# Hybrid encoder block on eight cores: reordered own tiles, four filler banks in the retention, and a DMA transpose for every second outer tile

### What does this kernel compute?

```python
def _layer(x, ...):                       # x: (1, 16384, 1024) float32
    h = _rmsnorm(x, norm_g)
    rq, rk, rv, rg, aq, ak, av, ag, mr, ma = _split_columns(h @ w_in)   # 512 512 1024 1024 1024 256 256 1024 1024 1024
    ret = _group_norm(_bidir_retention(rq, rk * 128 ** -0.5, rv, ret_log_decay))   # 4 heads, dk 128, dv 256, chunks of 128
    y_r = (silu(rg) * ret) @ w_ret_o
    att = _window_attention(qk_norm(aq), qk_norm(ak), av, attn_sink)    # 16 query, 4 key heads, window 128
    y_a = (silu(ag) * att) @ w_attn_o
    return x + (sigmoid(mr) * y_r + sigmoid(ma) * y_a) @ w_out

def step(state, kv_c):                    # retention, one direction, chunk after chunk
    return state * chunk_decay + kv_c, state
# o = (q k^T * decay) v + (q * q_dec) state, forward plus backward
```

### What does the change do?

Three parts. In the state pass the outer tiles 25, 27, ..., 111 (44 of 112) are no longer transposed by TensorE and copied by ScalarE; SyncE issues a `dma_start_transpose` from the tile's buffer to one of four new buffers of 2 KB a partition. In the own tiles VectorE runs the update of the backward state before the mean square of a later tile, and its part of the decay tables one tile later. In the retention the fillers go round over four PSUM banks (0, 1, 6, 7) where they had two, the outputs have one pair of banks (4, 5) where they had two pairs, so each tile's outputs wait for the group norm of the tile before, and TensorE's second half of the state product of the next tile comes after the outputs of this one. The rest are waits that follow from these.

```diff
--- before.py
+++ after.py
@@ -169,6 +169,7 @@
     rstd = A(198.5625, 16, F32)
     ss2 = A(198.625, 16, F32)
     ctab = A(199, 8 * 512, F32, "p (n c) -> p n c", n=8)
+    xTl = [A(118 + 2 * j, 2048, BF16, "p (k t) -> p k t", k=8) for j in range(4)]
     sqs = A(203, 2048, BF16)
     E1 = A(110, 2048, F32, "p (t h) -> p t h", h=4)
     ksb = [A(205 + j, 1024, BF16, "p (h t) -> p h t", h=4) for j in range(2)]
@@ -178,6 +179,20 @@
 
     d_small, d_ctab, d_cmask, d_cvec = sem("d_small"), sem("d_ctab"), sem("d_cmask"), sem("d_cvec")
     d_oblk, d_ident, d_ones, d_wk, d_wkv = sem("d_oblk"), sem("d_ident"), sem("d_ones"), sem("d_wk"), sem("d_wkv")
+    XT0 = 25
+
+    def by_dma(t):
+
+        return t >= XT0 and t % 2 == 1
+
+    def n_made(t):
+
+        return t if t <= XT0 else XT0 + (t - XT0) // 2
+
+    def made_tile(m):
+        return m if m < XT0 else XT0 + 1 + 2 * (m - XT0)
+
+    d_xtl = [sem("d_xtl%d" % j) for j in range(4)]
     d_xr = [sem("d_xr%d" % j) for j in range(8)]
     v_lg, v_vec, a_exp, v_w, v_wkg = sem("v_lg"), sem("v_vec"), sem("a_exp"), sem("v_w"), sem("v_wkg")
     v_jz, a_jt, v_jt = sem("v_jz"), sem("a_jt"), sem("v_jt")
@@ -236,6 +251,12 @@
         e.dma_start(out=cmask, in_=cmask_d).then_inc(d_cmask, 16)
         e.dma_start(out=cvec, in_=cvec_d).then_inc(d_cvec, 16)
         e.dma_start(out=oblk, in_=const_d[:, cidx["oblk"] * 128:(cidx["oblk"] + 1) * 128]).then_inc(d_oblk, 16)
+        for t in range(XT0, NO, 2):
+            m = (t - XT0) // 2
+            e.wait_ge(d_xr[t % 8], 16 * (t // 8 + 1))
+            if m >= 4:
+                e.wait_ge(t_k, t - 7)
+            e.dma_start_transpose(out=xTl[m % 4], in_=xr[t % RX]).then_inc(d_xtl[m % 4], 16)
 
     def pool_state(e):
         def load_x(s):
@@ -277,10 +298,12 @@
         for s in range(1, LEAD):
             square(s)
         for t in range(NO):
-            e.wait_ge(t_tp, t + 1)
-            if t >= 3:
-                e.wait_ge(t_k, t - 2)
-            e.activation(out=xT[t % 3], in_=tpb[t % 2], func=AF.Copy).then_inc(a_xt, 1)
+            if not by_dma(t):
+                m = n_made(t)
+                e.wait_ge(t_tp, m + 1)
+                if m >= 3:
+                    e.wait_ge(t_k, made_tile(m - 3) + 1)
+                e.activation(out=xT[m % 3], in_=tpb[m % 2], func=AF.Copy).then_inc(a_xt, 1)
             if t + LEAD < NO:
                 square(t + LEAD)
             elif t + LEAD < NO + 3:
@@ -377,7 +400,7 @@
     def own_transposes(e, q):
         e.wait_ge(v_hn, q + 1)
         if q < 2:
-            e.wait_ge(a_xt, NO)
+            e.wait_ge(a_xt, n_made(NO))
         else:
             e.wait_ge(a_ht, q - 1)
         for k in range(8):
@@ -387,12 +410,13 @@
     def pe_state(e):
         e.wait_ge(d_ident, 16)
         for t in range(STEPS):
-            if t < NO:
+            if t < NO and not by_dma(t):
+                m = n_made(t)
                 e.wait_ge(a_sq, t + 1)
-                if t >= 2:
-                    e.wait_ge(a_xt, t - 1)
+                if m >= 2:
+                    e.wait_ge(a_xt, m - 1)
                 for k in range(8):
-                    o = e.transpose(out=tpb[t % 2][:, k, :], in_=xr[t % RX][:, 128 * k:128 * (k + 1)], identity=ident)
+                    o = e.transpose(out=tpb[m % 2][:, k, :], in_=xr[t % RX][:, 128 * k:128 * (k + 1)], identity=ident)
                 o.then_inc(t_tp, 1)
             u = t - JLAG
             if u >= 0:
@@ -408,13 +432,19 @@
                 o.then_inc(t_j, 1)
             if 1 <= t <= NO:
                 s = t - 1
-                e.wait_ge(a_xt, s + 1)
+                if by_dma(s):
+                    m = (s - XT0) // 2
+                    e.wait_ge(d_xtl[m % 4], 16 * (m // 4 + 1))
+                    xTs = xTl[m % 4]
+                else:
+                    e.wait_ge(a_xt, n_made(s) + 1)
+                    xTs = xT[n_made(s) % 3]
                 if s == 0:
                     e.wait_ge(v_wkg, 1)
                 if s >= 2:
                     e.wait_ge(v_kp, s - 1)
                 for k in range(8):
-                    o = e.matmul(banks[PS_K[s % 2]], lhsT=xT[s % 3][:, k, :], rhs=w_kg[:, k, :],
+                    o = e.matmul(banks[PS_K[s % 2]], lhsT=xTs[:, k, :], rhs=w_kg[:, k, :],
                                  start=(k == 0), stop=(k == 7))
                 o.then_inc(t_k, 1)
             if t in (NO + 3, NO + 5, NO + 7):
@@ -524,11 +554,11 @@
                 second_values(q - 1)
             if q + 2 < NI:
                 own_normalise(e, q + 2)
+            update(q - 3)
             if q + 3 < NI:
                 own_mean_square(e, q + 3)
-            update(q - 3)
-            if 6 <= q < 10:
-                h = q - 6
+            if 7 <= q < 11:
+                h = q - 7
                 e.wait_ge(a_td, h + 1)
                 e.tensor_tensor(out=tD[0], in0=tD[0], in1=ctab[:, 6, :], op=ALU.mult)
                 e.tensor_tensor(out=tD[1], in0=tD[1], in1=ctab[:, 7, :], op=ALU.mult).then_inc(v_tm, 1)
@@ -648,7 +678,8 @@
     rs = A(47.75, 16, F32)
     nmr = A(47.8125, 16, F32)
     PS_SC, PS_KV = 2, 3
-    PS_O = [[4, 5], [6, 7]]
+    PS_O = [4, 5]
+    PS_R = [0, 1, 6, 7]
     d_wro = sem("d_wro")
     t_kq, a_kq, t_q, a_q, v_q = sem("t_kq"), sem("a_kq"), sem("t_q"), sem("a_q"), sem("v_q")
     a_pf, p_kf, t_kv, t_sc, v_su, v_at = sem("a_pf"), sem("p_kf"), sem("t_kv"), sem("t_sc"), sem("v_su"), sem("v_at")
@@ -697,7 +728,7 @@
     r_place = {g: u for u, g in enumerate(r_order)}
 
     def r_bank(g):
-        return r_place[g] % 2
+        return PS_R[r_place[g] % 4]
 
     def r_seq(kind, i):
 
@@ -705,10 +736,17 @@
 
     def r_free(e, g):
 
-        if r_place[g] < 2:
+        u = r_place[g]
+        if u < 2:
             e.wait_ge(a_ht, NI)
-            return
-        kind, i = r_order[r_place[g] - 2]
+        elif u < 4:
+            e.wait_ge(v_bsu, LAST)
+        else:
+            r_read(e, r_order[u - 4])
+
+    def r_read(e, g):
+
+        kind, i = g
         if kind == "kt":
             e.wait_ge(a_kq, r_seq(kind, i) + 1)
         elif kind == "z":
@@ -719,6 +757,10 @@
             e.wait_ge(v_rg, i + 1)
         else:
             e.wait_ge(a_ro, i + 1)
+
+    def r_last(e, bank):
+
+        r_read(e, [g for g in r_order if r_bank(g) == bank][-1])
 
     def pe_ret(e):
         def kv(n, half):
@@ -751,12 +793,10 @@
             e.wait_ge(v_q, 2 * (n // 2) + 2)
             if n == 0:
                 e.wait_ge(a_bpb, NOWN)
-            if n == 1:
-                e.wait_ge(v_bsu, LAST)
-            if n >= 2:
-                e.wait_ge(a_tn, n - 1)
+            if n >= 1:
+                e.wait_ge(a_tn, n)
             for h in range(4):
-                bank = banks[PS_O[n % 2][h // 2]][:, 256 * (h % 2):256 * (h % 2 + 1)]
+                bank = banks[PS_O[h // 2]][:, 256 * (h % 2):256 * (h % 2 + 1)]
                 vsl = slice(256 * h, 256 * (h + 1))
                 e.matmul(bank, lhsT=ATb[n % 2][:, h, :], rhs=v_tok[:, n, vsl], start=True, stop=False)
                 e.matmul(bank, lhsT=qfT[n // 2 % 2][:, h, n % 2, :], rhs=Pfb[n % 2][:, vsl], start=False, stop=False)
@@ -778,9 +818,9 @@
                     pe_ret_out(e, g[1], banks[r_bank(g)])
                 else:
                     pe_ret_filler(e, g)
+            outputs(i)
             if i + 1 < NOWN:
                 kv(i + 1, 1)
-            outputs(i)
             for g in FB[i]:
                 if g[0] == "ro":
                     r_free(e, g)
@@ -878,7 +918,7 @@
                 e.wait_ge(t_z, n)
             for h in range(4):
                 o = e.activation(out=tn[:, 256 * h:256 * (h + 1)],
-                                 in_=banks[PS_O[n % 2][h // 2]][:, 256 * (h % 2):256 * (h % 2 + 1)],
+                                 in_=banks[PS_O[h // 2]][:, 256 * (h % 2):256 * (h % 2 + 1)],
                                  func=AF.Identity, scale=rs[:, h:h + 1], bias=nmr[:, h:h + 1])
             o.then_inc(a_tn, 1)
 
@@ -954,7 +994,7 @@
             for h in range(4):
                 e.wait_ge(t_o, 4 * n + (h | 1) + 1)
                 e.bn_stats(out=st[:, h, :],
-                           in_=banks[PS_O[n % 2][h // 2]][:, 256 * (h % 2):256 * (h % 2 + 1)]).then_inc(v_st, 1)
+                           in_=banks[PS_O[h // 2]][:, 256 * (h % 2):256 * (h % 2 + 1)]).then_inc(v_st, 1)
             if n >= 1:
                 e.wait_ge(v_nmr, n)
             for h in range(4):
@@ -1143,7 +1183,7 @@
     def filler_free(e, g):
 
         if place[g] < 2:
-            e.wait_ge(a_tn, NOWN)
+            r_last(e, PS_G[place[g]])
             return
         kind, i = order[place[g] - 2]
         if kind == "q":
@@ -1200,8 +1240,9 @@
                     e.wait_ge(v_su, 2 * LAST)
                 elif s == 2:
                     pe_ret_filler(e, ("z", LAST))
-                    e.wait_ge(a_z, NOWN)
-                    e.wait_ge(a_ro, 24)
+                    r_last(e, 0)
+                elif s == 3:
```

(3 more changed lines are left out.)

### Where does the old version spend its time?

The page is one execution under the profiler, slowest core; times in us unless marked ns, Lnnn a source line. Parts: engine busy times, 40 slices in busy tenths (PEclk is TensorE's granted clock), DMA queues, the critical chain, the costliest instruction groups (busy, mean ns, idle before and its releaser), DMA issues.

```text
span 1358.1 us, 23338 instructions; the slowest of 8 cores (1352.5 to 1358.1 us)
## 1 busy us (share of the span) xinstructions
PE 1210.0 (89%) x7548; PEld 612.8 (45%) x7548; DVE 719.3 (53%) x1512; ACT 650.4 (48%) x976; POOL 301.1 (22%) x331
## 2 busy tenths in 40 slices
PE   0999999999999997797678888996988989999998
PEld 0555555555555453345445444442434444444443
DVE  4355555555555743445565453454467656576433
ACT  3855555555555254454445555442565554555300
POOL 2211111111100021112122121423134425343110
PEclk9999999999999998898999999999899999999999
DMA  9984444455550145105000027430030000003156
GB/s 185 156 134 63 63 63 63 63 74 70 74 75 6 47 91 112 47 16 78 2 1 1 1 40 126 68 61 0 1 63 1 1 1 1 1 1 63 62 184 250
DMA packets 37189, 81.88 MB, mean 60 GB/s; under 512 B 3408, under 2 KB 6736, under 8 KB 37072
## 3 DMA queue, kind: packets, MB, share of 16 engines
q0 software_dynamic: 29008, 52.50, 26.2%
q1 hardware_dynamic: 8064, 27.89, 6.1%
HBM read 124.48 MB, written 8.39 MB: 98 GB/s over the span
## 4 chain that ended last, share of the span: by engine, by line
PE 75%; DVE 9%; issue 6%; ACT 6%; DMA 2%; POOL 2%; DVEq 0%; ACTq 0%; POOLq 0%
PE ps_all L417 14%; PE ps_all L406 13%; PE ps_all L1173 4%; PE ps_all L1651 4%; PE ps_all L1361 4%; PE ps_all L593 4%; PE ps_all L1396 4%; PE ps_all L1387 4%; PE ps_all L395 4%; PE ps_all L835 3%; PE ps_all L821 3%; PE ps_all L1378 3%; PE ps_all L1208 2%; PE ps_all L813 2%; DMA arena<-x 2%
## 5 line engine op out<-in xcount | busy, mean ns | idle before, releaser
L417 PE MATMUL ps_all<-arena 128*128 128x512 bf16 x896 | 213.3, 381 | 8.8 <-ACT arena L283 8.8
L406 PE MATMUL ps_all<-arena 128*128 128x512 bf16 x896 | 210.9, 379 | 0.0
L283 ACT ACTIVATE arena<-ps_all 128x1024 bf16<-128x1024 bf16 x112 | 114.7, 1024 | 188.9 <-PE ps_all L395 188.0
L349 DVE TENSOR_TENSOR arena<-ps_all,arena 128x512 bf16<-128x512 f32 x112 | 77.4, 691 | 193.7 <-PE ps_all L417 193.7
L417 PEld LDWEIGHTS ps_all<-arena 128*128 128x128 bf16 x896 | 87.6, 98 | 113.6 <-issue 10.7
L246 POOL DMA_DIRECT2D arena<-x x112 | 59.4, 533 | 335.8 <-ACT arena L264 333.2
L264 ACT ACTIVATE arena<-arena 128x1024 bf16<-128x1024 bf16 x112 | 117.6, 1050 | 9.2 <-DMA arena<-x 9.1
L406 PEld LDWEIGHTS ps_all<-arena 128*128 128x128 bf16 x896 | 83.2, 98 | 80.9 <-issue 0.2
L1419 ACT ACTIVATE arena<-ps_all 128x1024 bf16<-128x1024 f32 x96 | 97.6, 1021 | 28.6 <-PE ps_all L1332 28.4
L593 PE MATMUL ps_all<-arena 128*128 128x512 bf16 x384 | 96.4, 406 | 3.1 <-ACT arena L449 3.1
L395 PE MATMUL ps_all<-arena 128*128 128x128 bf16 x896 | 69.3, 221 | 21.7 <-ACT arena L264 21.7
(11 more groups left out here) (166 smaller groups left out, 1839.2 us busy)
## 6 DMA issues: line engine op xcount, KB each, us to landing
arena<-x POOLq DMA_DIRECT2D x112, 256.0 KB, 9.1
arena<-x SPq DMA_DIRECT2D x34, 512.0 KB, 4.5
arena<-w_in POOLq DMA_DIRECT2D x4, 2048.0 KB, 17.5
out<-arena SPq DMA_DIRECT2D x16, 512.0 KB, 3.5
arena<-w_in POOLq DMA_DIRECT2D x3, 1024.0 KB, 12.7
arena<-w_in POOLq DMA_DIRECT2D x1, 3072.0 KB, 26.2
arena<-w_in POOLq DMA_DIRECT2D x8, 256.0 KB, 10.2
arena<-w_ret_o POOLq DMA_DIRECT2D x1, 2048.0 KB, 19.4
```

The costliest lines, as they stand in the source:

```text
L283: e.activation(out=xT[t % 3], in_=tpb[t % 2], func=AF.Copy).then_inc(a_xt, 1)
L406: o = e.matmul(banks[PS_J[u % 3]], lhsT=xr[s % RX][:, 128 * b:128 * (b + 1)], rhs=kp[s % RK], start=(j == 0), stop=(j == 7))
L417: o = e.matmul(banks[PS_K[s % 2]], lhsT=xT[s % 3][:, k, :], rhs=w_kg[:, k, :], start=(k == 0), stop=(k == 7))
```

### What were the times without the change?

| | |
|---|---|
| time, median of 3 runs | 1361.29 us (lowest 1359.88) |
| the profiled execution | 1359.63 us, span 1358.1 us (slowest core; the cores 1352.5 to 1358.1 us) |
| busy over the span | PE 1210.0 us (89%), DVE 719.3 (53%), ACT 650.4 (48%), POOL 301.1 (22%) |
| 28 to 463 us, state pass | PE busy 430.42 of 435.00 us, granted clock 1.00, DMA share 0.51 |
| 530 to 548, 548 to 562 us, own tiles | PE busy 10.90 of 18.00 and 9.29 of 14.00 us, clock 0.81 and 0.75 |
| 562 to 613 us, own tiles | PE busy 13.30 of 14, 12.45 of 14, 12.60 of 14, 9.00 of 9 us, clock 0.88, then 1.00 |
| 640 to 830 us, retention | PE busy 150.87 of 190.00 us, clock 0.99 |
| issue to landing | x to the arena: 256 KB from GpSimd's queue 9.1 us, 512 KB from SyncE's queue 4.5 us |

### What did the forecast say?

The prediction took TensorE to bound the kernel in the state pass. State pass 20, own tiles 17 and retention 12 gave 49 us off 1361, or 1312; 3 us allowed for late transfers made 1315, range 1297 to 1341 us.

### What happened to the run time?

Change in run time: -5.5%.

The changed kernel takes 1284.66 us (median; before 1360.59 us measured beside it), a ratio of 0.9445, 95% interval 0.9423 to 0.9466: 76 us gone, where 46 were forecast. Some executions of either kernel ran slower on one die; the ratios use the others alone, and where such runs spoil a median the time is given as the ratio times 1360.5 us.

The account below looks back on a forecast made before the run.

Parts of the forecast that it names:

- the direction: Whole kernel: faster by over 2%, chance 0.78; within 2%, 0.12; slower by over 2%, 0.10.
- an allowance that was not needed: State pass and first own tiles: 3 us added for transposes that come late and own loads queued behind them.
- The retention, forecast 12 us: Retention: filler banks and later state product cut TensorE's waits, outputs wait for the group norm; 12 us net.
- several like them: Retention: gate and query evictions, 14.0 us, called the largest of several similar waits; the others given no size.
- The fear of the new wait: Retention: with one pair of banks, outputs wait for the group norm before them; included in 12 us net.
- a joint claim of the prediction: Retention: four filler banks and the later state product together attack 8.4 us and 14.0 us of waits.
- The state pass, forecast 20 us: State pass: 44 tiles spared a 0.45 us hold by transposes, 20 us, if each transposed tile arrives in time.
- a risk at 400 us: First own tiles: their loads, now queued behind the transposes, may come late; part of the 3 us allowed.
- The own tiles, forecast 17 us: Own tiles: update before mean square and less waiting for decay tables cut TensorE's waits; 17 us, some as clock.
- The rival: State pass: a transpose holds its queue longer than two steps, at 10 us each; 1433 us; slower by over 2%: 0.10.

### Why was the prediction wrong: the direction and the state pass held, the retention was sized at less than half?

The main cause of the measured 76 us: three stages that follow each other, each bound by TensorE's own work and waits, became shorter independently. The largest gain is the retention's, where four PSUM banks instead of two for the fillers (the matrix products placed between the steps of a tile) took away 30 us of small waits. With the retention part alone undone the kernel took 0.9643 of the time before, against 0.9445 with it (27 us); without the DMA transposes 0.9614 (23 us); with VectorE's old order in the own tiles 0.9606 (22 us). In sum that is 72 of the 76 us.

The forecast was 1315 us and the kernel took 1284.66. Of the 30 us between them some 16 lie in the retention, 5 in the own tiles, 3 at the start of the kernel, and 3 are an allowance that was not needed; the rest, about 3 us, is not put down to a stage.

**The retention, forecast 12 us, measured 27 to 28: the step that failed.** The prediction counted 8.4 us of waits for the state product and 14.0 us for the two longest waits of fillers for their banks, called the rest "several like them", and gave 12 us of it as net, for the outputs of a tile would now wait for the group norm of the tile before. Two errors lie in it, both of size:

- The sum was not made. In the retention with two filler banks the nine lines of fillers' waits add up to 30.2 us in 32 places, none longer than 1.7 us. The waits of the whole stage were 44.3 us in 49 places on core 0; with the change they are 21.6 us in 21 places, 16.1 us of them the new wait for the group norm. So 30.2 us of fillers' waits and 9.1 us of the state product's (10.4 to 1.3) went, and 16.1 us came. The fear of the new wait was right, but it was set against 22 us of gross gain where there were 39.
- The busy time was put at no change. In the same stretch TensorE's busy time also fell, from 178.3 to 173.6 us on core 0, at nearly the same clock (0.98 and 0.97); with the retention part alone undone, where the trace holds the same 1193 matmuls as with it, it was 177.7 us. The rest of the 27.6 us that the stage lost on core 0 is idle time, 45.0 us before (223.3 - 178.3) and 22.1 after (195.7 - 173.6). The likely reason is the tail of a matmul group: a group of eight matmuls of 512 columns lasts 1.89 us to its modelled end, but in a chain without waits the next group starts after 1.73 us, so that each wait lays bare 0.16 us more. With 28 places fewer, an estimate is 28 x 0.16 = 4.5 us, against the 4.7. It rests on modelled ends, no run tried it by itself, and between the cores of the changed kernel the busy time of the stretch differs by 2 us (172.2 to 174.2). The Trainium skill, "TensorE: Matmul & The Clock Gate", section "Single matmul latency", gives a single matmul a constant of about 166 ns beyond its columns at the full clock; the 0.16 us of this trace is of that size.

Which of the two changes in the retention did it was a joint claim of the prediction, and half of it was wrong. With four filler banks and the state product's second half in its old place, the stage took 197.2 us instead of 195.7; with the new place and the old banks (two for the fillers, two pairs for the outputs) it took 221.4 instead of 223.4, and the whole kernel 1312 us, as with neither. So the banks are worth 26 us of the stretch and the place 1.5 to 2. The 10.5 us wait of the state product looked like a cost of its own. It was not: with four banks TensorE came to the outputs ahead of the group norm whichever of the two stood first, and the idle time stood before the one or before the other (13.0 + 4.8 us with the state product first, 1.3 + 16.1 us with it last, core 0); with two banks, TensorE saved 8.2 us there and waited longer at fillers behind it, so that only 1.5 us of idle time went in the stage.

**The state pass, forecast 20 us: right.** Here TensorE bounds the kernel, and every second tile is spared its transposes. The price was read as the time by which eight transposes hold back the next matmul, 0.45 us from one start to the next, and not as their 0.61 us in the group's row. Without the DMA transposes the pass was 19.7 us longer; 44 x 0.45 = 19.8. That a transposed tile would arrive in time also held: a transpose landed after 5.0 us (median), with two steps, 7.35 us, for each. Single ones took up to 15.7 us on core 0, and TensorE still had no wait for one, as they are issued eight steps, some 29 us, ahead of their use. The loads of the first own tiles, now issued behind the transposes, made ScalarE wait 3.4 us in two places, but TensorE's first projection came no later behind the last accumulation (3.7 us, as before). The allowance of 3 us was not needed.

**A term that the sum did not have: 3 us at the start.** The prediction saw that the loads of the first own tiles would stand behind the transposes on SyncE's queue, and counted this as a risk at 400 us. In the trace there is a gain at 20 us: three loads of 512 KB are no longer issued beside those of the first outer tiles, and the first key product starts 3.2 us earlier. Without the DMA transposes it started at 32.5 us again. Only together with the transposes was this move made, so the link to the loads is read from the traces (ScalarE waits 5.7 instead of 10.2 us for outer tiles in the first 40 us) and not shown by a run of its own.

**The own tiles, forecast 17 us, measured 22.** The mechanism held: the backward state product waited 21.9 us for VectorE's copy behind the state update, and the update before the mean square takes most of that away. (The 34.5 us that the mean square waited for ScalarE were those from 530 us on; over the whole stage it was 51.5 us in 14 places. The sum does not use them.) With only the decay tables put back, 5 us of the stage returned; the update alone thus brings 17. Against the kernel with both put back, the stage has on core 0 14 us less idle time, and 7 us less busy time for the same matmuls, as the clock granted in it rose from 0.92 to 0.98. The prediction named both the waits and the clock, but gave 17 us for the two together without a size for either.

**The rival, a transpose that holds its queue for longer than two steps,** did not come about. It would have made the kernel slower, 1433 us. From 200 to 400 us 27 transposes landed with a median of 3.9 us, one every two steps.

### What carries over to other kernels?

When an in-order engine waits in many small places for the same resource, add up every line of its waits in the stage before sizing a change (here 30.2 us in nine lines, where the two longest show 14.0); then set the new wait that the change brings against that whole sum. Look at the busy time too: here it fell by 4 to 5 us with the waits. A wait that stands just ahead of another is not worth its own length: move or remove it and see whether the next one grows (13.0 + 4.8 us against 1.3 + 16.1 us here). For a queue that gets new work in front, look also at what the delayed transfers used to compete with.

### What did the runs show of the hardware that was not expected?

The DMA transposes cost about as much of the DMA engines' time as the plain loads beside them. In the stretch from 200 to 400 us of the changed kernel, queues with packets, MB and share of 16 engines, then issues with the time to landing:

```profile
q0 software_dynamic: 7776, 14.16, 48.4%
q1 hardware_dynamic: 28512, 7.08, 22.7%
...
arena<-x POOLq DMA_DIRECT2D x53, 256.0 KB, 10.0
arena<-arena SPq DMA_TRANSPOSE x27, 3.9
```

One transpose of 128 x 1024 bf16 goes in 28512 / 27 = 1056 packets of about 250 bytes and takes 0.227 x 200 / 27 = 1.68 us of all 16 engines, 7.08 MB / 27 = 262 KB at 156 GB/s. By the same count the loads beside them moved 14.16 MB in 0.484 x 200 = 96.8 us, 146 GB/s. The loads of x landed after 10.0 us (core 0) where it was 8.6 in the same stretch before (core 7), and from 40 us to the end of the state pass ScalarE waited for no outer tile, before or after. The Trainium skill, "DMA: Bandwidth & Descriptors", section "Latency and other measured facts", gives 261 GB/s for the DMA transposes of one kernel, with a middle dimension that is not contiguous; here, between loads that take 48% of the engines' time, it was 156, and the measurement decides for this case.
